# Encoder layer on 8 cores: rotary angle work spread differently over the first block of projections, and one ones matmul issued a tile later

### What is the reference?

```python
half = B_ROPE // 2
inv_freq = ROPE_THETA ** (-jnp.arange(half, dtype=jnp.float32) / half)
ang = positions.astype(jnp.float32)[..., None] * inv_freq
cos, sin = jnp.cos(ang), jnp.sin(ang)

h = rms_norm(x, norm_mix[l])
proj = h @ w_in[l]
qa, ka, va, cq, ckv, kr = jnp.split(proj, SPLIT_POINTS, axis=-1)
...
qb = (rms_norm(cq, q_norm[l]) @ w_q_up[l]).reshape(B, S, B_HEADS, B_NOPE + B_ROPE)
q_nope, q_pe = jnp.split(qb, [B_NOPE], axis=-1)
q_pe = apply_rope(q_pe, cos[:, :, None, :], sin[:, :, None, :])
kvb = (rms_norm(ckv, kv_norm[l]) @ w_kv_up[l]).reshape(B, S, B_HEADS, B_NOPE + B_V)
k_pe = apply_rope(kr, cos, sin)
```

### Which lines change?

In the first block the three sine pieces (0, 2, 4) go ahead of the loop over tiles, behind the norms of the first four x tiles, and the three cosine pieces (1, 3, 5) go to tiles 2, 4 and 6, ahead of the copies of those steps. In every block the ones matmul of ckv0 is issued behind pe3 (k = 19) where it was behind pe2 (k = 18).

```diff
@@ tensor
-                if k in (9, 10, 11, 18, 21):
-                    sums(b, (9, 10, 11, 18, 21).index(k))
+                if k in (9, 10, 11, 19, 21):
+                    sums(b, (9, 10, 11, 19, 21).index(k))
                 if b < 7 and k in (12, 14, 16, 18):
                     transposes(4 * (b + 1) + (k - 12) // 2)
@@ vector
         for t in range(4):
             normed(t)
+        for k in (0, 2, 4):
+            angles(k)
         late = []
         for b in range(8):
             for k, (kind, i) in enumerate(TILES):
                 R = NTILE * b + k
                 if b < 7 and k < 4:
                     square_sums(4 * (b + 1) + k)
+                if b == 0 and k in (2, 4, 6):
+                    angles((1, 3, 5)[(k - 2) // 2])
                 if kind in ("q", "k", "v") and i % 2 == 1:
@@
                 if b < 7 and 6 <= k < 10:
                     normed(4 * (b + 1) + k - 6)
-                if b == 0 and k < 6:
-                    angles((0, 2, 4, 1, 3, 5)[k])
```

### What does the profiler show before the change?

The page is one execution under the profiler, slowest core; times in us unless marked ns, Lnnn a source line. Parts: engine busy times, 40 slices in busy tenths (PEclk is TensorE's granted clock), DMA queues, the critical chain, the costliest instruction groups (busy, mean ns, idle before and its releaser), DMA issues.

```text
span 2633.2 us, 42031 instructions; the slowest of 8 cores (2625.4 to 2633.2 us)
## 1 busy us (share of the span) xinstructions
PE 2479.1 (94%) x14339; PEld 1095.5 (42%) x14600; DVE 1569.5 (60%) x1670; ACT 1366.9 (52%) x1811; POOL 257.9 (10%) x390
## 2 busy tenths in 40 slices
PE   5999999998999998999986999999999999999998
PEld 2444444444333334333323444444444444444444
DVE  6666555556898996999974534444454444444433
ACT  3455557776887885888864332333323233333321
POOL 1000011110000000000010211202021110202120
PEclk9999999999999999999987999999999999999999
DMA  9644256536994002020014424434252433424241
GB/s 202 194 143 140 91 130 109 121 81 178 111 110 69 5 9 45 13 81 13 25 37 156 122 79 127 122 105 120 73 152 73 148 101 112 120 77 128 73 140 64
DMA packets 148027, 263.37 MB, mean 100 GB/s; under 512 B 60128, under 2 KB 101088, under 8 KB 145248
## 3 DMA queue, kind: packets, MB, share of 16 engines
q0 software_dynamic: 37552, 120.09, 20.8%
q1 hardware_dynamic: 110272, 140.59, 18.7%
HBM read 240.18 MB, written 65.54 MB: 116 GB/s over the span
## 4 chain that ended last, share of the span: by engine, by line
PE 81%; issue 6%; DVE 5%; ACT 5%; DMA 2%; SPq 1%; another core or an unknown queue 0%; ACTq 0%; DVEq 0%
PE psum L950 11%; PE psum L926 11%; PE psum L935 10%; PE psum L739 7%; PE psum L604 6%; PE psum L713 6%; PE psum L834 4%; PE psum L718 4%; PE psum L629 3%; PE psum L655 2%; PE psum L902 2%; PE psum L857 2%; DVE arena L1467 2%; PE psum L634 2%; PE psum L600 2%
## 5 line engine op out<-in xcount | busy, mean ns | idle before, releaser
L1467 DVE TENSOR_TENSOR arena<-arena 128x2048 f32<-128x2048 f32 x240 | 556.0, 2317 | 41.4 <-ACT arena L1125 19.2
L1125 ACT ACTIVATE arena<-psum 128x1024 bf16<-128x1024 f32 x512 | 496.4, 1022 | 117.4 <-PE psum L718 109.7
L1223 ACT ACTIVATE arena<-psum 128x512 f32<-128x512 f32 x176 | 105.0, 596 | 460.4 <-PE psum L926 460.2
L926 PE MATMUL psum<-arena 128*128 128x512 bf16 x1382 | 330.5, 380 | 2.9 <-ACT arena L1206 1.6
L935 PE MATMUL psum<-arena 128*128 128x512 bf16 x1363 | 326.9, 379 | 2.4
L1559 DVE SCALAR_TENSOR_TENSOR arena<-arena,psum 128x512 f32<-128x512 f32 x176 | 120.9, 687 | 324.9 <-ACT arena L1223 323.2
L950 PE MATMUL psum<-arena 128*128 128x512 bf16 x1365 | 312.0, 379 | 1.8
L713 PE MATMUL psum<-arena 128*128 128x512 bf16 x993 | 261.9, 379 | 15.8 <-ACT arena L1125 11.7
L739 PE MATMUL psum<-arena 128*128 128x512 bf16 x993 | 261.1, 381 | 14.7 <-ACT arena L1080 10.2
L604 PE MATMUL psum<-arena 128*128 128x512 bf16 x944 | 216.2, 384 | 12.2 <-DVE arena L1334 7.1
L1045 ACT ACTIVATE arena<-psum 128x896 bf16<-128x896 f32 (+2 forms) x192 | 177.8, 930 | 70.9 <-PE psum L634 70.7
(11 more groups left out here) (147 smaller groups left out, 2821.4 us busy)
## 6 DMA issues: line engine op xcount, KB each, us to landing
arena<-wg_bf POOLq DMA_DIRECT2D x176, 256.0 KB, 3.0
arena<-wu_bf POOLq DMA_DIRECT2D x176, 256.0 KB, 3.0
arena<-x SPq DMA_DIRECT2D x64, 512.0 KB, 6.2
out<-arena SPq DMA_DIRECT2D x32, 512.0 KB, 3.0
lat_d<-arena SPq DMA_DIRECT2D x8, 1024.0 KB, 5.8
wg_bf<-w_gate POOLq DMA_DIRECT2D x1, 5632.0 KB, 56.9
wu_bf<-w_up POOLq DMA_DIRECT2D x1, 5632.0 KB, 109.3
wd_bf<-w_down POOLq DMA_DIRECT2D x1, 5632.0 KB, 153.9
```

Source lines behind the costliest of these rows:

```text
L926: ins = e.matmul(out=ps[j % 2], lhsT=wgu[J % 3][:, 0, c, :], rhs=hgF[:, c, :], start=(c == 0), stop=(c == 7))
L1125: e.activation(out=PT5[G % 3][:, kt % 2, :], in_=psum[:, SLOT_OF[q, kt] % 3 * 1024:SLOT_OF[q, kt] % 3 * 1024 + 1024], func=AF.Exp, scale=S ...
L1467: e.tensor_tensor(out=accD, in0=accD, in1=PT5[G % 3].rearrange("p a b -> p (a b)"), op=ALU.add).then_inc(sem("ad"), 1)
```

### What were the times without the change?

| what | value |
| --- | --- |
| time, median of 3 runs | 2637.09 us |
| the profiled execution, its time | 2634.55 us |
| its span, slowest core (core 6) | 2633.2 us |
| spans of the 8 cores | 2625.4 to 2633.2 us |
| TensorE busy, whole span | 94% |
| VectorE, ScalarE busy, whole span | 60%, 52% |
| TensorE busy from 20 to 45 us, granted clock | 18.37 of 25.00 us, 1.00 |
| TensorE busy from 45 to 80 us, granted clock | 26.24 of 35.00 us, 0.95 |
| TensorE busy from 80 to 340 us, granted clock | 252.18 of 260.00 us, 1.00 |

### What did the forecast say?

TensorE was taken to set the pace in the projections, busy 252.18 of 260 us. First block 5.0 us plus the other seven blocks 5.4 us made 10.4 us, so 2626.7 us, range 2620 to 2632.5.

### Faster or slower?

Run time stayed within half a per cent, down by 0.33%.

| kernel | median, us | ratio of times to the kernel before, 95% interval |
| --- | --- | --- |
| before, run beside it | 2637.68 | |
| after | 2628.55 (2625.64 to 2630.04, 6 runs) | 0.9967 (0.9957 to 0.9977) |

The change makes the kernel 0.33% faster, 8.7 us by the ratio. Many executions in this study, of the kernel before too, fell under a lower clock and took 2.69 to 3.06 ms; all ratios here leave such runs out, so a plain median of all runs can stand above the ratio.

What follows compares the result with a forecast made beforehand.

Steps and rivals of the forecast that it cites:

- The wait of each block: Ahead of the ones matmul of ckv0, TensorE's wait of about 0.8 us gets filled; seven blocks after the first give 5.4 us.
- The waits for the copies of q3 and k1: First block: TensorE's waits of 2.35 and 2.97 us for banks vanish, 5.3 us; weights landing near 53.5 us leave 4.7 us.
- The first rotation "about 5 us earlier": First block: table writes run from about 47 to 56 us, so the rotation waiting for the table comes about 5 us earlier.
- The way to slower that was named: Sine operations (8.8 us) hold VectorE past its copies, TensorE loses full clock once per block: 2646 us; chance of slower 0.04.
- the first term: First block: the first v tile and first rotation come earlier by the angles' new place, 5.0 us in the sum.

### Why was the prediction right in its sum and wrong in one of its two terms?

**The main cause.** The kernel is 8.7 us faster by the ratio (0.9967, 0.9957 to 0.9977), and in the main because TensorE no longer stops ahead of the ones matmul of ckv0 in seven of the eight blocks: by the traces this is 6.6 of the 7.0 us that are gained at the start of the scores. With this matmul moved alone, the kernel took 0.998 (0.9969 to 0.999) of the time before. In every kernel that has it at its new place, five of five, the stretch from the second block's first v tile to the scores lasts 246.92 us in the mean, and in every kernel that has it at the old place, five of five, 253.4 to 253.5 us: 6.5 to 6.6 us. The angles' new place alone gave 1.0003 (0.9993 to 1.0013).

**The wait of each block: right in mechanism, sized too low.** The prediction said that pe3 and the transposes fill the time for which TensorE waited for ScalarE's square, seven times 0.78 us, 5.4 us, and that no reader of the sum is late for it. Both held, but a block became 0.94 us shorter in the mean of the seven and not 0.78 us: a stop costs the wait and also the tail of the last matmul, 0.16 us, which overlaps with the next one where there is no stop. The term was 1.1 us too small.

**The waits for the copies of q3 and k1: right.** The prediction said that waits of 2.35 and 2.97 us for copies of VectorE vanish and that the first v tile cannot start ahead of its weights, near 53.5 us, which leaves 4.7 us. No such wait is left on any core (4.0 us in the mean before); the tile starts at 53.92 us in the mean of the cores, 3.8 us earlier, and on seven of the eight cores behind a wait for those weights of 0.2 to 2.3 us.

**The first rotation "about 5 us earlier", with the table of cosine and sine: this step failed.** It took the issue of the 16 writes of the table at about its old pace from 47 us on, to 56 us, and their landing and all that follows at their old distance. The issue came near that: on core 6, where the numbers were read, from 47.5 to 56.6 us, and in the mean of the cores from 48.2 us (48.9 before) to 57.9 us, 2.6 us earlier. The start hardly moved, since ScalarE takes up the sine only behind its copy of k2, which waits for TensorE, and that for the k weights. The landing is what failed. The load of the table, which waits for the last write, was issued at 63.5 us and 64.2 us before, only 0.7 us earlier, and the first rotation started 0.6 us earlier (70.5 against 71.1 us). The last weights landed in the same stretch, at 64.5 us. With 256 columns of weights left out the load of the table was issued 2.5 us earlier though the writes were issued at the same time, and without the change it was 2.3 us earlier (with the last write issued 0.6 us earlier). So TensorE, 3.8 us early, waited 4.39 us for the first rotation and not 1.02 us, and the second block's first v tile came 0.45 us earlier (give or take 1.3 us, one standard error), against the 5 us of the forecast.

**And the table was only the first in the row.** With the first block's cosine and sine taken from x, so that no table was waited for, the second block's first v tile came at 97.48 us with the change and 97.37 us without; VectorE then waited for the positions. With that wait gone too, 98.94 and 99.11 us; then it waited for x of the third block. In these two pairs the test's own transfer also delayed the k weights and left a lead of only 1.8 and 1.4 us to begin with. With the 256 columns of weights left out the lead was 3.6 us, and 0.5 us of it was left at the second block. Table, positions and x are issued by one queue, one behind the other, and the latter two only when the table's writes have landed. So a gain of VectorE and TensorE in this stretch is mostly waited away at the next transfer.

**The way to slower that was named, and a cost that was not in the sum.** The prediction feared that the sine operations hold VectorE past its copies, and that TensorE loses its full clock once per block. Neither came: no copy was waited for ahead of the first v tile, and from 100 to 345 us the granted clock was 1.00 on all eight cores. But the longer wait for the table did cost clock, in the first block: 0.7 us more than before in the mean.

**The sum.** 5.0 + 5.4 us were forecast, 2626.7 us, and 2628.55 us were measured. By the traces it was 0.5 + 6.6 us at the start of the scores. The sum was near in part by luck: the first term was 4.5 us too high, the second 1.1 us too low, and the time, by the ratio 6 to 11 us lower, can't tell 7 from 10 us.

**What stays open.** The two parts measured alone give 5.3 us and -0.8 us, each give or take 2.7 us, both together 8.7 give or take 2.6 us. Whether the angles are worth 0 or 2 us isn't settled. At the second block's first v tile, moving the angles alone gave 1.6 us, and moving them where the ones matmul had been moved already gave 1.4 us. The whole change gave 0.5 us there with the 256 columns left out, and -0.1 and 0.2 us with the waits taken out. Each of these is uncertain by 0.7 to 1.5 us. The whole times of the last three pairs are 9.8, 3.7 and 9.5 us apart and the starts of their scores 6.9, 6.4 and 6.7 us: the whole time scatters too much to settle it. Whether sines issued earlier by ScalarE would bring the table forward wasn't tried.

### What carries over to other kernels?

Before a gain in a prologue is added to the sum, list the transfers that the same stretch still has to wait for, in the order of their queue, and ask of each whether it comes earlier too. Here, with the mean DMA share above 1 up to 60 us, moving compute hardly moved their arrival (0.7 us), but 512 KB left out did (2.3 to 2.5 us). A small wait that comes back in every block is the safer gain, and on TensorE it is worth more than the wait shown, by the tail of the matmul ahead of it.

### What did the runs show of the hardware that was not expected?

- A stop of TensorE between 128x512 matmuls cost 0.94 us where the row shows a wait of 0.78 us (272.01 - 270.42 - 0.65 us, against 0.81 us for the shown length of pe2).
- The wait for the table also costs clock, and not always in the matmuls right behind it. TensorE from pe3 on, core 4 of the kernel before, where nothing is waited for, and of the kernel after:

```profile
70.81 0.81 PE L597 MATMUL psum<-arena 128*128 128x512 bf16 x3
71.45 3.62 PE L604 MATMUL psum<-arena 128*128 128x512 bf16 x16
```

```profile
69.00 0.81 PE L597 MATMUL psum<-arena 128*128 128x512 bf16 x3 [2.98 <-DVE arena L1300]
...
69.86 5.30 PE L604 MATMUL psum<-arena 128*128 128x512 bf16 x16
```

  The granted clock from 70 to 72 us was 1.00 before and 0.51 after, nearly the lower level of 1.2 GHz. Seven of the eight cores after lost clock in this way (waits of 2.82 to 8.33 us), and one with a wait of 1.38 us did not; before, four did (waits of 1.45 to 2.48 us), and four with no wait or 0.58 us did not. In the four kernels without the wait no core did. But the length of the wait alone does not tell: in the kernel with the ones matmul alone, core 1 waited 2.84 us and its 16 matmuls took 3.62 us.
- The 16 small writes of the table (128 KB each) took 3.3 to 7.9 us to land before (median 4.8 us) and, issued earlier, 5.6 to 7.8 us after (median 6.8 us), on core 6.
